# A hybrid decoder step: the opening's gate products and sends reordered, and one convolution cut into taps

## The chip, the cores and the metric

The program runs on one core of a Trainium2 chip. The metric is the device time of one execution in microseconds, the median of several runs. Five engines work side by side: TensorE (PE, with its weight loads PEld), VectorE (DVE), ScalarE (ACT), GpSimd (POOL) and SyncE (SP), which here only issues DMAs. Each engine runs its own instructions in order, and they wait for each other on semaphores.

## The reference, cut to what matters

One inference step of a decoder trunk with two layers (an even one and an odd one) for a prompt of 2048 tokens and 8 samples of 4 new tokens. All of it is float32, and the model dimension is 1024. The even layer holds four gated DeltaNet heads (A) and four retention heads (B):

```python
def even_layer(x, norm_g, w_in, conv_w, a_log, dt_bias, a_norm, b_norm, w_out, s_delta, conv_buf, s_ret):
    h = rms_norm(x, norm_g)
    aq, ak, av, az, ab, aa, bq, bk, bv, bg = split_cols(h @ w_in, EVEN_SPLITS)
    qkv, conv_new = causal_conv(jnp.concatenate([aq, ak, av], -1), conv_buf, conv_w)
    aq, ak, av = split_cols(jax.nn.silu(qkv), (W_A, W_A, W_A))
    aq = l2_norm(heads(aq, H_A)) * HEAD_DIM ** -0.5
    ak = l2_norm(heads(ak, H_A))
    beta = jax.nn.sigmoid(ab)
    g = -jnp.exp(a_log) * jax.nn.softplus(aa + dt_bias)
    o_a, s_delta_new = gated_delta_chunked(aq, ak, heads(av, H_A), g, beta, s_delta)
    ...
def causal_conv(x, buf, w):          # four taps along the tokens
    xp = jnp.concatenate([buf, x], axis=1)
    y = xp[:, 0:L] * w[0]
    for j in range(1, CONV_W):
        y = y + xp[:, j:j + L] * w[j]
```

`ab` and `aa` are the gate logits, four columns each. The odd layer (forgetting attention and windowed attention, with caches) and the final projection are not touched.

## The kernel before

The stages follow one another, each in a block of its own that ends with a barrier over all engines: `opening`, `heads_A`, `heads_B`, the output projection, the odd layer, `finish`.

**The opening** loads x in 17 tiles (16 of 128 tokens and one of the 32 sample tokens) into six slots. Even tiles are issued by SP, odd ones by POOL; from the seventh on, a tile's load waits until the tile six earlier has been turned by PE (`x_turned`) and squared by ACT (`squared`). PE turns each tile in two halves of four transposes into PSUM; DVE copies the left half to `xT` (L326), and ACT squares the tile (L354) and copies the right half (L356). DVE's fifth pass also waits for the gate weights (`gw_loaded`) and scales them (L333). PE's program holds the gate products between the tiles: `gate_strip(n)` (L286) multiplies the 32 gate columns by 512 tokens in 8 matmuls and writes PSUM partitions 32n to 32n+31; strips 0 to 2 stand before tiles 6, 10 and 14, strip 3 behind the last tile, and behind it 8 small matmuls for the samples (L308). From the sums of squares ACT makes the reciprocal root (L359, L361), DVE spreads it on diagonals (L337), PE multiplies these by ones (L313, L315), and DVE and ACT copy the result to `rstd` (L340, L366).

SP's order behind the tiles is: four loads of the first head's weights (L401), ten small vectors (L249), then four sends of `xT` to DRAM (`x_kept`, L254; each waits for the copies of its tokens). It ends with waits for the vectors and the weights, but not for the sends: their semaphores `x_sent[n]` are waited for in `heads_A`, by DVE.

**heads_A** begins with DVE scaling `xT` for runs of 520 tokens (`scale_tokens`, L607, eight instructions each). POOL mixes halves of it (`mix_group`, L497 and below) and PE makes the products (`product`, L469), both behind `x_ready[n]`.

Each head then computes q, k, v and a gate by products in 8 groups, and the convolution follows on DVE (`convolve`, L977 and L979), one run of 520 tokens at a time. The last run of the values stands inside the first of the head's five inverses. An inverse (`gi` 0 to 3 for four tiles of 128 tokens each, then one for the samples) is a chain between three engines: DVE prepares masked decay matrices (L1096 to L1112), PE multiplies (L868), DVE takes the results (`take`, L1155 to L1158) and ACT copies others (`copy_product`, L1292). DVE's `others()` (L1124 to L1135) stands behind the second `take`. The last product of an inverse is copied by ACT to `WK`. From the second inverse on, PE and ACT also carry the state of the tiles before (`recur` on PE, L805 to L813, and `keep_u`, `keep_o` on ACT, L1296 and L1300). At the head of each inverse ACT takes three exponentials (L1313 to L1316); in the first it goes on with two Silus, of the last run of the values (`soft_values(1)`, L1239) and of the gate (`soft_gates(1)`, L1233). Going from exponentials to Silus and back needs a table load on ACT each time.

Of the kernel before, what the change touches and what calls it, by code (L numbers as in the profile page):

```python
# [23 lines left out]
KT = D_MODEL // P  # L24
# [173 lines left out]
def opening(nc, k, io):  # L198

    with ExitStack() as c:  # L200
# [8 lines left out]
        s = {n: sem(n) for n in names}  # L209
# [29 lines left out]
        @block.sync  # L239
        def _(sp):  # L240
            sp.dma_start(k.pack, io.c_pack).then_inc(s["const_loaded"], 16)
            for t in range(0, TILES + 1, 2):
                load_tile(sp, t)
                if t == 4:
                    sp.dma_start(conv_rows[0:24, :], io.state_delta_conv[0].rearrange("b r c -> (b r) c")).then_inc(s["rows_loaded"], 16)
                    sp.dma_start(conv_rows[24:28, :], io.conv_w[0]).then_inc(s["rows_loaded"], 16)
            load_weights(sp, k, io, ("A", 0), s["w_loaded"])
            for dst, src in vectors:
                sp.dma_start(dst, src).then_inc(s["vec_loaded"], 16)  # L249
            for n in range(NG):  # L250
                t = slice(2 * GW * n, 2 * GW * (n + 1))
                for copied in ("left_copied", "right_copied"):
                    sp.wait_ge(s[copied], min(TILES + 1, -(-2 * GW * (n + 1) // P)))
                sp.dma_start(k.x_kept[:, :, t], k.xT[:, :, t]).then_inc(k.x_sent[n], 16)  # L254
            sp.wait_ge(s["vec_loaded"], 16 * len(vectors))
            sp.wait_ge(s["w_loaded"], 64)

# [15 lines left out]
        @block.tensor  # L273
        def _(pe):
            def turn_rows():
                pe.wait_ge(s["rows_loaded"], 32)
                for j in range(12):
                    last = pe.transpose(k.ps[7][:, j * 28:(j + 1) * 28], conv_rows[:, j * P:(j + 1) * P], k.c("ident")[0:28, 0:28])
                last.then_inc(s["rows_turned"], 1)

            def gate_strip(n):
                pe.wait_ge(s["gw_scaled"], 1)
                for copied in ("left_copied", "right_copied"):
                    pe.wait_ge(s[copied], 4 * n + 4)
                for j in range(KT):
                    pe.matmul(k.ps[4][32 * n:32 * n + 32, :], gw[:, j, :], k.xT[:, j, n * 512:(n + 1) * 512], start=(j == 0), stop=(j == KT - 1))  # L286

            pe.wait_ge(s["const_loaded"], 16)
            for t in range(TILES + 1):
                n = width(t)  # L290
                if t % 4 == 2 and t > 4:
                    gate_strip(t // 4 - 1)
                pe.wait_ge(x_loaded[t % SLOTS], 16 * (t // SLOTS + 1))
                for half, copied in ((0, "left_copied"), (1, "right_copied")):
                    if t >= 2:
                        pe.wait_ge(s[copied], t - 1)
                    for j in range(4):
                        kk = 4 * half + j
                        last = pe.transpose(k.ps[2 * (t % 2) + half][:, j * P:j * P + n], xrow[0:n, t % SLOTS, kk * P:(kk + 1) * P],
                                            k.c("ident")[0:n, 0:n])  # L300
                    last.then_inc(s["x_turned"], 1)
                if t == 8:
                    turn_rows()
            gate_strip(3)
            pe.wait_ge(s["left_copied"], TILES + 1)
            pe.wait_ge(s["right_copied"], TILES + 1)
            for j in range(KT):
                last = pe.matmul(k.ps[5][0:32, 0:TS], gw[:, j, :], k.xT[:, j, T:NT], start=(j == 0), stop=(j == KT - 1))  # L308
            last.then_inc(s["gates_made"], 1)

            pe.wait_ge(s["diag_made"], 1)
            for n in range(4):
                pe.matmul(k.ps[n], k.c("ones"), diag[:, 4 * n:4 * n + 4, :].rearrange("p t n -> p (t n)"), start=True, stop=True).then_inc(s["spread"], 1)  # L313
            pe.wait_ge(s["rows_copied"], 1)
            pe.matmul(k.ps[7][:, 0:TS], k.c("ones")[0:TS, :], diag[0:TS, TILES, 0:TS], start=True, stop=True).then_inc(s["spread"], 1)  # L315
# [89 lines left out]
NG = NT // (2 * GW)  # L405
# [67 lines left out]
def mix_group(pool, k, s, w, mix, g):  # L473
# [19 lines left out]
        return  # L493
    if mix.fresh and q == 0:
        if mix.scaled:
            pool.wait_ge(mix.scaled[n], 1)
        pool.tensor_tensor(k.xT[:, low, t2], k.xT[:, high, t2], k.xT[:, low, t2], ALU.subtract).then_inc(s["x_mixed"], 1)  # L497
        pool.wait_ge(s["x_mixed"], n + 1)
    if g:
# [103 lines left out]
def scale_tokens(dve, k, n, scaled):  # L603

    t = slice(2 * GW * n, 2 * GW * (n + 1))
    for j in range(KT):
        last = dve.scalar_tensor_tensor(k.xT[:, j, t], k.xT[:, j, t], k.g_even[:, j:j + 1], k.rstd[:, t], ALU.mult, ALU.mult)  # L607
    last.then_inc(scaled[n], 1)


def heads_A(nc, k, io):

    with ExitStack() as c:
# [322 lines left out]
        def _(dve):  # L936
            d = Order(dve, s["dve_order"])
            seen = 0
            for h in range(H):
# [20 lines left out]
                    dve.tensor_copy(convo[:, 3:27].rearrange("p (b r) -> p b r", r=3),  # L960
                                    raw[:, m, 3 + T:].rearrange("p (b r) -> p b r", r=7)[:, :, 4:7]).then_inc(s["conv_kept"], 1)

                def convolve(m, n):

                    done = LAST * h + (NG if m == 2 else 0) + n + 1
                    dve.wait_ge(s["taken"], 5 * done - (m != 0))
# [4 lines left out]
                    if n == NG - 1:  # L971
                        parts.append((Q[:, m, T:NT].rearrange("p (b l) -> p b l", l=L),
                                      lambda j: raw[:, m, 3 + T:].rearrange("p (b r) -> p b r", r=7)[:, :, j:j + L]))
                    for j in range(4):
                        for out, src in parts:
                            if j == 0:
                                last = dve.tensor_scalar(out, src(0), cw[:, m, 0:1], None, ALU.mult)  # L977
                            else:
                                last = dve.scalar_tensor_tensor(out, src(j), cw[:, m, j:j + 1], out, ALU.mult, ALU.add)  # L979
                        d.after(last)  # L980
                    if n == NG - 1 or (m, n) == (2, NG - 2):
                        dve.engine_nop().then_inc(s["conv_done"], 1)

                def take_rows(m):
# [99 lines left out]
                for gi, (t0, ng, w) in enumerate(groups):  # L1084
# [13 lines left out]
                    dve.tensor_tensor(v3(DT), v3(X0), mask(pre + "not_causal"), ALU.subtract).then_inc(s["exp_in"], 1)  # L1098
                    if gi == 0:
                        keep_rows(2)  # L1100
                        convolve(2, NG - 1)
                    dve.wait_ge(s["exp_out"], base(h, "exp_out") + 3 * gi + 2)
                    d.after(dve.tensor_tensor(v3(A), v3(X1), repeat(hcol[0:w, 3, ti:ti + ng], 2, w), ALU.mult))
                    dve.wait_ge(s["grams"], base(h, "grams") + 2 * gi + 1)
# [35 lines left out]
                    def take(todo):  # L1140
# [8 lines left out]
                        if step < last_step:  # L1149
                            next_state(step)  # L1150
                            step += 1

                    hmask = lambda n, half: repeat(k.c(n)[0:w, 0:w], 1, len(half))
                    made = lambda bank, h2, half: place(bank, h2)[0:w, 0:len(half) * w].rearrange("p (g n) -> p g n", n=w)
# [49 lines left out]
        def _(act):  # L1204
            made = 0
            for h in range(H):
# [103 lines left out]
                for gi, (t0, ng, w) in enumerate(groups):  # L1310
# [3 lines left out]
                    act.wait_ge(s["exp_in"], base(h, "exp_in") + 2 * gi + 2)  # L1314
                    act.activation(DT[0:w, 0:ng * w], DT[0:w, 0:ng * w], ACT.Exp).then_inc(s["exp_out"], 1)
                    act.activation(g_exp[:, 0:ng * w], g_row[:, t0:t0 + ng * w], ACT.Exp).then_inc(s["exp_out"], 1)  # L1316
                    if gi == 0:
                        soft_values(1)
                        soft_gates(1)
                    f = gi % 2  # L1320
                    step, last_step = (2 * G * (gi - 1), 2 * G * gi) if gi else (-20, -20)
                    if w != P:
# [3 lines left out]
                    else:  # L1326
# [4 lines left out]
                        for dst in (None, N2, N4, N, None, NTr, None, NTr, None, NTr, None):  # L1331
# [4 lines left out]
                            if step < last_step:  # L1336
                                follow(step)
                                step += 1
                        copy_product(WK[f], -1.0)
                        for rest in range(step, last_step):  # L1340
                            follow(rest)
                        continue
# [1661 lines left out]
```

## Time and profile before

| | |
|---|---|
| median of three runs | 4230.87 us (4230.01 to 4239.61) |
| the profiled execution | 4243.91 us, span 4242.1 us |
| PE busy | 3866.5 us (91% of the span) |
| DVE, ACT, POOL busy | 1868.6, 1038.7, 999.6 us |
| opening | from 0 to about 76.6 us |
| the first inverses of the four heads A | near 218, 464, 710 and 960 us |

Start times count from the start of the span. A timeline row gives start, duration, engine, line, operation, what it writes and reads, the count of merged instructions, and in brackets the idle time of its engine before it with what ended it. PEclk is the granted clock of TensorE, 1.00 for 2.4 GHz and 0.50 for 1.2 GHz.

### The profile page before, as it was taken

How to read it: one execution, taken by the hardware profiler on the slowest of the kernel's cores; microseconds unless marked ns; L12 is line 12 of the kernel's file. 1: busy time of each engine (PE TensorE's matmuls, PEld its weight loads, DVE VectorE, ACT ScalarE, POOL GpSimd, SP SyncE). 2: the span in 40 equal slices, each digit the busy share in tenths (PEclk: the TensorE clock that was granted, in tenths of full speed). 3: DMA queues.
4: the chain of work that ended last, by engine and by line, in shares of the span. 5: the costliest groups of instructions: out<-in, count | busy, mean ns of one | idle time of the engine just before them, and what ended most of it. 6: DMA issues, size and time to landing. Idle time of an engine off the chain costs nothing. (4 is left out here: it accounts for less than half of the span.)

```text
span 4242.1 us, 65078 instructions
## 1 busy us (share of the span) xinstructions
PE 3866.5 (91%) x25639; PEld 2915.7 (69%) x25639; DVE 1868.6 (44%) x4362; ACT 1038.7 (24%) x1793; POOL 999.6 (24%) x508
## 2 busy tenths in 40 slices
PE   6889899898899998898999999999999997988987
PEld 3787777788678776455787878787887884443443
DVE  3775656657223323223534353525243354444442
ACT  3333324333211122111323232222223231000111
POOL 3201000010445433003523334241525320000000
PEclk8999999999899999999999999999999998998997
DMA  6305132240616645420201010102021026888886
GB/s 208 117 6 137 36 97 76 30 138 6 200 23 200 176 107 189 128 84 14 51 21 41 21 41 20 41 23 61 3 63 41 23 101 213 271 303 300 276 285 225
DMA packets 274027, 465.94 MB, mean 110 GB/s; under 512 B 22473, under 2 KB 158542, under 8 KB 268986
## 3 DMA queue, kind: packets, MB, share of 16 engines
q1 hardware_dynamic: 214046, 264.58, 21.5%
q10 hardware_dynamic: 48528, 152.06, 10.6%
q0 software_dynamic: 11152, 45.13, 3.0%
q8 instruction: 207, 3.39, 0.3%
q14 instruction: 94, 0.77, 0.1%
HBM read 390.70 MB, written 137.99 MB: 125 GB/s over the span
## 5 line engine op out<-in xcount | busy, mean ns | idle before, releaser
L469 PE MATMUL ps<-xT,big 128*128 128x260 f32 x2688 | 642.7, 389 | 41.5 <-DVE xT L607 16.0
L469 PEld LDWEIGHTS ps<-xT,big 128*128 128x128 f32 x2688 | 518.2, 194 | 131.8 <-issue 27.2
L521 POOL TENSOR_TENSOR rstd<-xT,rstd 128x1040 f32<-128x1040 f32 x96 | 230.8, 2404 | 768.6 <-PE ps L469 768.5
L2591 PE MATMUL ps<-o_words,big 128*128 128x512 f32 x512 | 289.5, 654 | 26.7 <-DVE xT L2745 13.9
L503 POOL TENSOR_TENSOR rstd<-xT 128x1040 f32<-128x1040 f32 x96 | 229.3, 2389 | 254.0 <-PE ps L469 253.9
L2058 PE MATMUL ps<-vtok,wt 128*128 128x128 f32 x1696 | 239.4, 281 | 35.0 <-DVE wt L2219 34.7
L508 POOL TENSOR_TENSOR rstd<-xT,rstd 128x1040 f32<-128x1040 f32 x96 | 261.9, 2728 | 7.5
L2058 PEld LDWEIGHTS ps<-vtok,wt 128*128 128x128 f32 x1696 | 210.7, 193 | 48.8 <-DVE wt L2219 47.9
L1767 PE MATMUL ps<-big,wout 128*128 128x416 f32 x640 | 226.8, 517 | 18.9 <-DMA big<-scr_o 18.9
L469 PE MATMUL ps<-rstd,wmix 128*128 128x260 f32 x1024 | 239.8, 384 | 0.0
L2688 DVE STREAM_TRANSPOSE big<-rstd 128x512 f32<-128x512 f32 x312 | 207.1, 691 | 60.9 <-DMA rstd<-in_cache_fox_k 50.9
L553 DVE TENSOR_TENSOR big<-held,ps 128x260 f32<-128x260 f32 x192 | 81.6, 425 | 329.6 <-PE ps L469 329.5
L469 PEld LDWEIGHTS ps<-rstd,wmix 128*128 128x128 f32 x1024 | 194.3, 191 | 37.7 <-issue 10.1
L1767 PEld LDWEIGHTS ps<-big,wout 128*128 128x128 f32 x640 | 122.6, 192 | 122.5 <-issue 102.9
L483 POOL TENSOR_TENSOR wmixA<-big 128x512 f32<-128x512 f32 x8 | 12.7, 1592 | 741.1 <-DMA big<-in_w_in_even 572.4
L534 ACT COPY big<-ps 128x260 f32<-128x260 f32 x112 | 42.0, 375 | 570.2 <-PE ps L469 570.2
L2281 ACT ACTIVATE sc<-sc,stat 128x512 f32<-128x512 f32 (+11 forms) x108 | 113.4, 1050 | 195.0 <-DVE stat L2180 194.9
L469 PE MATMUL ps<-rstd,big 128*128 128x260 f32 x640 | 153.6, 383 | 0.0
L2015 PE MATMUL ps<-big 128*128 128x512 f32 (+3 forms) x320 | 148.8, 547 | 3.5 <-DVE vtok L2148 3.5
L2565 PEld LDWEIGHTS ps<-vring,big 128*4 128x4 f32 x2496 | 43.2, 87 | 155.0 <-issue 140.1
L543 DVE TENSOR_TENSOR held<-held,ps 128x260 f32<-128x260 f32 x64 | 27.2, 425 | 272.3 <-PE ps L469 272.3
L2565 PE MATMUL ps<-vring,big 128*4 128x128 f32 x2496 | 123.8, 293 | 25.2 <-issue 18.0
(501 smaller groups left out, 7176.6 us busy)
## 6 DMA issues: line engine op xcount, KB each, us to landing
rstd<-in_cache_fox_k SPq DMA_DIRECT2D x256, 256.0 KB, 4.2
vring<-in_cache_fox_v ACTq DMA_DIRECT2D x240, 256.0 KB, 4.7
out_win_k_sample<-in_cache_win_k ACTq DMA_DIRECT2D x8, 4088.0 KB, 29.2
out_win_v_sample<-in_cache_win_v ACTq DMA_DIRECT2D x8, 4088.0 KB, 42.4
grp<-sums_kept SPq DMA_DIRECT2D x56, 520.0 KB, 4.3
big<-in_w_in_odd SPq DMA_DIRECT2D x32, 512.0 KB, 6.8
o_words<-scr_o POOLq DMA_DIRECT2D x8, 2048.0 KB, 11.3
third<-sums_kept SPq DMA_DIRECT2D x28, 520.0 KB, 3.6
```

The costliest lines, as they stand in the source:

```text
L469: last = pe.matmul(bank[:, 0:GW], a[:, j, :], b[:, j, :], start=(j == 0 and i < 4), stop=(j == 3), skip_group_check=(i > 3))
L503: pool.tensor_tensor(mix.ta, k.xT[:, low, t2], k.xT[:, low, t1], ALU.add).then_inc(s["t_mixed"], 1)
L508: pool.tensor_tensor(mix.tb, k.xT[:, high, t2], mix.ta, ALU.subtract).then_inc(s["t_mixed"], 1)
L521: pool.tensor_tensor(mix.tc, k.xT[:, high, t1], mix.ta, ALU.subtract).then_inc(s["t_mixed"], 1)
L553: last = dve.tensor_tensor(out, x, y, ALU.add)
L1767: last = pe.matmul(k.ps[at % 4][:, 0:CH], wout[:, j, m * P:(m + 1) * P], o[:, n % 2, j, :], start=(j == 0), stop=(j == KT - 1))
L2015: last = pe.matmul(out[:, 0:n], q, Q[:, 1, j * P:j * P + n], start=True, stop=not diag)
L2058: last = pe.matmul(k.ps[6 + i % 2][:, 0:P], wt[:, at % 2, jj * P:(jj + 1) * P], values(u, i, ch, jj), start=(ch + jj == 0), stop=(final an ...
L2281: act.activation(row, row, ACT.Exp, bias=stat[:, i % 3, 0:1], accum_out=stat[:, i % 3, 1:2]).then_inc(s["exp_done"], 1)
L2565: last = pe.matmul(k.ps[4][32 * hh:32 * hh + L, 0:P], weights[:, L * hh:L * hh + L], rows[:, hh * P:(hh + 1) * P], start=first, stop=final)
L2591: last = pe.matmul(k.ps[7], wout[:, unit, j, :], o[:, j, :], start=(j == 0), stop=(j == KT - 1))
L2688: dve.transpose(kt[:, at % 2, p % PAGES, :], kring[:, it % RING, :]).then_inc(s["k_turned"], 1)
```

## The change

In the opening the gate products leave the tile loop: all 32 of them stand behind the last tile, with the four strips inside the loop over the contraction. SP sends the first run of `xT` before the weights, the other three behind them, and the small vectors last. In `heads_A` `scale_tokens` counts its semaphore up after four and after eight instructions; PE's first product waits for one and POOL's mix for two. The last values' convolution, which stood in one piece ahead of the first inverse's decay matrices, is cut into its four taps, one behind each of the first four `take` calls. On ACT the two Silus move from behind the exponentials of the first inverse to behind its last copy.

```diff
@@ opening, SP
-            load_weights(sp, k, io, ("A", 0), s["w_loaded"])
-            for dst, src in vectors:
-                sp.dma_start(dst, src).then_inc(s["vec_loaded"], 16)
-            for n in range(NG):
+            def send(n):
                 t = slice(2 * GW * n, 2 * GW * (n + 1))
                 for copied in ("left_copied", "right_copied"):
                     sp.wait_ge(s[copied], min(TILES + 1, -(-2 * GW * (n + 1) // P)))
                 sp.dma_start(k.x_kept[:, :, t], k.xT[:, :, t]).then_inc(k.x_sent[n], 16)
+
+            send(0)
+            load_weights(sp, k, io, ("A", 0), s["w_loaded"])
+            for n in range(1, NG):
+                send(n)
+            for dst, src in vectors:
+                sp.dma_start(dst, src).then_inc(s["vec_loaded"], 16)
             sp.wait_ge(s["vec_loaded"], 16 * len(vectors))
             sp.wait_ge(s["w_loaded"], 64)
@@ opening, PE
-            def gate_strip(n):
-                pe.wait_ge(s["gw_scaled"], 1)
-                for copied in ("left_copied", "right_copied"):
-                    pe.wait_ge(s[copied], 4 * n + 4)
-                for j in range(KT):
-                    pe.matmul(k.ps[4][32 * n:32 * n + 32, :], gw[:, j, :], k.xT[:, j, n * 512:(n + 1) * 512], start=(j == 0), stop=(j == KT - 1))
-
             for t in range(TILES + 1):
                 n = width(t)
-                if t % 4 == 2 and t > 4:
-                    gate_strip(t // 4 - 1)
...
-            gate_strip(3)
+            pe.wait_ge(s["gw_scaled"], 1)
             pe.wait_ge(s["left_copied"], TILES + 1)
             pe.wait_ge(s["right_copied"], TILES + 1)
+            for j in range(KT):
+                for n in range(4):
+                    pe.matmul(k.ps[4][32 * n:32 * n + 32, :], gw[:, j, :], k.xT[:, j, n * 512:(n + 1) * 512], start=(j == 0), stop=(j == KT - 1))
@@ mix_group, scale_tokens
-            pool.wait_ge(mix.scaled[n], 1)
+            pool.wait_ge(mix.scaled[n], 2)
...
-    last.then_inc(scaled[n], 1)
+        if j % 4 == 3:
+            last.then_inc(scaled[n], 1)
@@ heads_A, DVE
-                def convolve(m, n):
+                def convolve(m, n, taps=range(4)):
...
-                    for j in range(4):
+                    for j in taps:
...
-                    if n == NG - 1 or (m, n) == (2, NG - 2):
+                    if j == 3 and (n == NG - 1 or (m, n) == (2, NG - 2)):
                         dve.engine_nop().then_inc(s["conv_done"], 1)
...
                     if gi == 0:
                         keep_rows(2)
-                        convolve(2, NG - 1)
+                    taps_left = list(range(4)) if gi == 0 else []
...
                         if step < last_step:
                             next_state(step)
                             step += 1
+                        if gi == 0 and taps_left and len(halves) == 2:
+                            j = taps_left.pop(0)
+                            convolve(2, NG - 1, (j,))
@@ heads_A, ACT
-                    if gi == 0:
-                        soft_values(1)
-                        soft_gates(1)
...
                         copy_product(WK[f], -1.0)
+                        if gi == 0:
+                            soft_values(1)
+                            soft_gates(1)
```

## Rows read from the trace of the kernel before

**Rows 1.** The page, busy time by engine.
```profile
PE 3866.5 (91%) x25639; PEld 2915.7 (69%) x25639; DVE 1868.6 (44%) x4362; ACT 1038.7 (24%) x1793; POOL 999.6 (24%) x508
```

**Rows 2.** Timeline of the opening, all engines.
```profile
16.26 1.07 ACT L354 ACTIVATE junk<-xrow 128x1024 f32<-128x1024 f32 x1
...
17.77 1.08 ACT L354 ACTIVATE junk<-xrow 128x1024 f32<-128x1024 f32 x1
...
24.20 1.06 ACT L354 ACTIVATE junk<-xrow 128x1024 f32<-128x1024 f32 x1 [4.78 <-DMA xrow<-in_x_prompt]
...
48.27 7.05 PE L286 MATMUL ps<-xT,gw 128*32 128x512 f32 x16
...
59.44 0.24 ACT L356 COPY xT<-ps 128x128 f32<-128x128 f32 x1
...
64.48 10.49 SPq L254 DMA_DIRECT2D x_kept<-xT  x4
...
65.60 3.70 PE L313 MATMUL ps<-xrow,pack 128*128 128x512 f32 x8
...
71.57 0.17 DVE L344 COPY big<-ps 32x32 f32<-32x32 f32 x1
...
76.58 1.38 DVE L952 COPY cw_head<-conv_cols 128x4 f32<-128x4 f32 x3 [4.84 <-PEq L152]
```

**Rows 3.** Windows: PE, PEld, DVE, ACT, POOL busy, PEclk, DMA share, GB/s.
```profile
46.00:65.00 19.00, 18.18 (x91) 7.86 (x90) 5.85 (x7) 12.21 (x24) 0.00 (x0) 1.00 0.76 119
65.00:89.00 24.00, 8.04 (x20) 4.26 (x18) 14.75 (x23) 1.07 (x2) 7.61 (x4) 0.65 0.97 355
```

**Rows 4.** DMA issues to landing: tile 7 (issued at 13.41), first and last send.
```profile
xrow<-in_x_prompt POOLq DMA_DIRECT2D x1, 512.0 KB, 13.1
...
x_kept<-xT SPq DMA_DIRECT2D x1, 2080.0 KB, 7.4
...
x_kept<-xT SPq DMA_DIRECT2D x1, 2080.0 KB, 19.7
```

**Rows 5.** Timeline of the last stage, PE: two of four strips, two steps.
```profile
4231.06 0.39 PE L2612 MATMUL ps<-o_words,osample 128*32 128x256 f32 x2
...
4231.27 0.39 PE L2612 MATMUL ps<-o_words,osample 128*32 128x256 f32 x2
```

**Rows 6.** Timeline of the first head's first inverse, DVE.
```profile
219.62 0.62 DVE L977 TENSOR_SCALAR big<-raw,cw_head 128x488 f32<-128x488 f32 x2
220.28 2.74 DVE L979 SCALAR_TENSOR_TENSOR big<-raw,cw_head,big 128x488 f32<-128x488 f32 x6
223.06 0.69 DVE L1103 TENSOR_TENSOR big<-grp,hcol 128x512 f32<-128x512 f32 x1
...
229.23 0.42 DVE L1155 COPY big<-ps 128x256 f32<-128x256 f32 x1 [1.77 <-PE ps L868]
...
230.77 0.69 DVE L1124 TENSOR_TENSOR big<-ps,hcol 128x512 f32<-128x512 f32 x1
...
235.16 0.42 DVE L1156 TENSOR_TENSOR grp<-grp,ps 128x256 f32<-128x256 f32 x1 [0.59 <-PE ps L868]
236.06 0.87 DVE L1156 TENSOR_TENSOR grp<-grp,ps 128x256 f32<-128x256 f32 x2 [0.47 <-PE ps L868]
```

**Rows 7.** Timeline of the same stretch, ACT.
```profile
223.10 0.64 ACT L1239 ACTIVATE big<-big 128x520 f32<-128x520 f32 x1 [1.06 <-DVEq L982]
...
247.48 0.38 ACT L1292 ACTIVATE grp<-ps 128x256 f32<-128x256 f32 x1 [0.39 <-PE ps L900]
...
247.88 1.28 ACT L1313 ACT_TABLE_LOAD   x1
...
250.75 0.24 ACT L1296 COPY u<-ps 128x128 f32<-128x128 f32 x1
```

**Rows 8.** Windows of PE alone: busy, PEclk, DMA share, GB/s.
```profile
125.00:127.00 2.00, 0.00 (x0) 1.00 0.59 239
...
225.00:229.00 4.00, 3.68 (x17) 0.50 0.00 0
```

## The prediction

> **What bounds the kernel now.** I read the page's busy times first: TensorE is busy for 91% of the span [rows 1]. That share is of no use here, because the change touches no product of the big stages. It touches two places where PE is idle or is held by others, so each was read by itself: the timeline of the opening, then that of the first inverse of a head.
>
> In the opening [rows 2] the reader is to see three ends. The last tile is copied by ACT at 59.7. PE's spread of the root (L313) starts at 65.6, DVE's last copy ends at 71.7. But the next stage starts only at 76.6, with 4.8 us of idle DVE before it: SP's four sends take from 64.48 to 74.97 to issue, and SP must leave the block too. So SP's queue sets the end, and 1.6 us pass between its last instruction and the next stage. The sends take so long because the DMA engines are full: their share is 0.97 from 65 to 89, at 355 GB/s [rows 3], and the landings grow from 7.4 us for the first send to 19.7 us for the last [rows 4]. They come out in the order of issue, one behind the other. The last lands at about 89, inside the next stage, and nobody waits for it at the barrier.
>
> In the first inverse [rows 6, 7] DVE is the bound from 219.6: four taps of the convolution end at 223.06, then come L1103 and what PE waits for. ACT sits idle beside it.
>
> **The opening, part by part.** *Gate products.* A strip of 8 products takes 7.05 us at the full clock, 16 instructions of 0.43 us [rows 2]. Three strips leave the tile loop. Behind it the four strips run in one loop, each step of it in four different column groups. The trace has this form already: in the sample projection two strips read one tensor and two another, and each of the two pairs begins a new step every 0.21 us, for 256 columns [rows 5]; that is 0.42 us for 512, as long as one strip takes alone. 16 steps make 7 us instead of 28; at half the clock 14 us.
>
> *Tile loop.* What is left paces itself by ACT: 1.51 us a tile [rows 2]. Tile 6 isn't there before 24.2 (ACT waited 4.78 us for it) and tile 7 lands at 13.4 + 13.1 = 26.5 [rows 2, 4]; both loads were issued long before and don't move. From 26.5, nine steps of 1.51 bring the sample tile to 40.1 and its copy to 41.4 instead of 59.7. Gates end at 41.4 + 7 + 0.6 for the samples = 49. The root needs 65.6 - 59.7 = 5.9 us from the last copy, 47.3, so the gates hold the spread: 49 + 6.1 (from 65.6 to 71.7) gives 55 for DVE's last copy, 16 us earlier than before; with PE at half the clock about 66 (7 more for the gates, 4 for the spread).
>
> *SP's queue.* It is no longer compute that matters but what SP waits for. The sample tile's load is issued when tile 10 is squared, at 31 + 1.1 = 32.1, and `send(0)` behind it; data flow from about 33.7, as 1.1 us passed before the sends' data came up. From then on the engines have the same work as before between 46 and 89: 19 us at a share of 0.76 for weights and vectors, and 24 us at 0.97 for the sends, 14.4 + 23.3 = 37.7 us of full engines [rows 3]. Before, only the first 14.4 had to be over at the barrier. Now the vectors stand **behind** all four sends in the queue, and SP waits for them, so the block waits for nearly the whole 37.7: until 33.7 + 37.7 = 71.4. With 1.6 us the next stage starts at 73.0, not 76.6: **3.6 us gained**, of 13 that an earlier start seems to offer. That the weights come behind `send(0)` costs nothing, they land by about 55. The later vectors are wanted in later stages only.
>
> The Trainium skill bears on this (DMA: Bandwidth & Descriptors, section Queues, rings and completion order): each DMA engine consumes the descriptors of a ring in order, and a completion mark lands only after that engine's earlier writes. The growing landings agree [rows 4]. By that rule a vector spread over all engines can't overtake a send, and the sum is the 73.0 above; without it, were small transfers to pass, the stage could start at about 64.
>
> *Two counts in `scale_tokens`.* PE's first product may start some 3 us earlier, but the second waits for POOL's mix, which needs all eight: nothing. It is idle time that PE has anyway.
>
> **The first inverse, for each of four heads.** *Removed:* from 219.62 to 223.06, 3.4 us ahead of L1103 [rows 6]; the exponential that L1103 needs is there at 219.6. *Added:* taps behind four takes. The first costs 0.66, the others 0.91 each (2.74 / 3) [rows 6]. The first fits in the 1.77 us of idle before L1155 at 229.23. The second stands between the second take and `others()`, where DVE runs without a gap to 234.6: 0.91 on the path. The third meets 0.59 us of idle before 235.16: 0.35. The fourth stands after the take at 236.06, whose next instruction follows at once: 0.9 less what the third has already pushed, about 0.55. Together 1.8, bounds 0 (all covered) and 3.4 (none).
>
> *Clock.* PE is idle for 5.9 us before this inverse and then works at 0.50 until 229 [rows 8]. With the change the idle time is 2.5 us. After a gap of 2.4 us around 126 the granted clock had stayed at 1.00 [rows 8], so I take it to stay. Of 3.68 us of busy PE at half clock at most half could be saved, 1.8 us; DVE's four instructions lie in between, and I take 1.3. If the clock falls all the same: 0.
>
> So the last copy to `WK` comes 3.4 + 1.3 - 1.8 = 2.9 us earlier: it ends at 245.0, not 247.86.
>
> *Moved:* the two Silus. Before, they lay in ACT's idle time (1.06 us before L1239, more behind it): free. Now they stand between the last copy and the next inverse's exponentials: a table load of 1.28, the Silus (223.10 to 224.27) 1.17, and the load back of 1.28: 3.7 us where one load of 1.28 stood [rows 7]. Exponentials then start at 245.0 + 3.7 = 248.7; before at 247.88 + 1.28 = 249.16. Behind them DVE's L1103 waits, and `keep_u` at 250.75, for which PE's `recur` stands in front of the second inverse's products. So of 2.9 us **0.4 us** are left for each head, **1.6** in all. If the clock stays low it becomes a loss of 0.9 for each head.
>
> **Sum.** 3.6 + 1.6 = 5.2 us against the profiled 4243.9 (span 4242.1 and 1.8 around it), 0.12%. The profiled run is 13 us above the median; taken from the median, 4230.9 - 5.2 = **4226**. A measurement of this kernel can tell about 0.3%, 12.7 us, from no change.
>
> **Rivals.**
>
> *The vectors don't hold the block.* If they land before the sends are through, SP leaves when it has issued its last vector. The last send could be taken 14 us before it lands, as before (74.97 against 89), so at about 57, and no compute is in the way after 55: the stage starts between 59 and 73. I take 64, since the vectors must still be issued. Gain 12.6, with the inverses 14: 4217. For it: nothing in the rows shows a small transfer behind a big one. Against: the order of the sends. Chance 0.14.
>
> *The inverse's whole cut is gained.* Taps all in idle time, full clock: the copy to `WK` ends 4.7 us earlier, the exponentials 2.2; times four 9, with the opening 12.4: 4218. For it: the chain has idle time in most takes, but not at `others()`. 0.08.
>
> *The two Silus become the bound (slower).* If taps cost 3.4 and the clock stays low, nothing is gained before `WK`, and the exponentials start 2.4 us later in each head. While PE waits for `keep_u` it may drop its clock once more, costing another 1.3. That is 10 to 15 us against 3.6: 4238 on the average. It decides from the point at which the inverse's first part gains less than 2.4 us. 0.14.
>
> *The strips don't run side by side.* Then gates take 28 us, end at 70, and DVE's last copy comes at 76: the opening ends at 77.5, nothing gained, 4230. Rows 5 speak against it. 0.04.
>
> *The forecast:* 0.60, its own range 4220 to 4235.
>
> **How the numbers follow.** The first two rivals lie around the bound of 0.3% (4218.2); I count 0.13 of their 0.22 as beyond it, and 0.03 of the forecast: faster 0.16. Of the Silus' case 0.05 passes 4243.6, mostly with an opening that gains nothing: 0.05 slower. The rest, 0.79, is the same. The range reaches from the first rival, 4214 with a little from the taps, to the middle of the third, 4238.
>
> **What would show it.** Right: the next stage begins at about 73 with DMA engines full until just before and none of the sends' traffic behind it; DVE's last copy in the opening at about 55, 15 us or more before the end; gate products in steps of 0.43 us. In each head L1103 follows `keep_rows`, four pairs of tap instructions lie behind takes, and ACT shows two table loads with Silus between the last L1292 and L1313. Wrong: an opening that ends before 68 (vectors not held) or after 76 (weights or strips slower), the second inverse starting over 1.5 us earlier than before counted from L1096 of the first, or over 1 us later.

## The result, and the profile after

| | kernel before | changed kernel |
|---|---|---|
| median of 20 runs each, side by side | 4232.31 us (4224.04 to 4239.81) | 4246.41 us (4234.99 to 4258.63) |
| ratio, 95% interval | | 1.0033 (1.0024 to 1.0042) |
| the profiled execution | 4243.91 us, span 4242.1 | 4246.95 us, span 4245.2 |

The change makes the kernel 14 us slower (10 to 18). The forecast was 5 us faster, with 4238 as the upper end of the range: wrong in sign, and outside the range. The two profiled executions differ by 3 us only, because that of the kernel before lay 12 us above its median. So below, stages are compared and not whole spans, over several profiles of each kernel.

The page of the changed kernel, busy time by engine, answers to [rows 1]:

```profile
PE 3860.8 (91%) x25639; PEld 2929.0 (69%) x25639; DVE 1864.7 (44%) x4362; ACT 1037.9 (24%) x1793; POOL 998.2 (24%) x508
```

It shows little: the same counts of instructions, and busy times within half a per cent. Where engines wait, and where the clock falls, can't be seen in sums over the whole span.

**The opening.** The timeline of the changed kernel, in order of time, answers to [rows 2]:

```profile
42.68 9.40 PE L304 MATMUL ps<-xT,gw 128*32 128x512 f32 x64 [2.33 <-ACT xT L354]
...
46.92 0.22 PEld L304 LDWEIGHTS ps<-xT,gw 128*32 128x32 f32 x4 [0.63 <-issue]
...
48.47 0.13 PEld L304 LDWEIGHTS ps<-xT,gw 128*32 128x32 f32 x4 [0.29 <-issue]
...
49.38 7.64 SPq L251 DMA_DIRECT2D x_kept<-xT  x3
...
57.07 7.03 SPq L258 DMA_DIRECT2D g_odd<-in_norm_odd  x1
...
58.47 0.17 DVE L342 COPY big<-ps 32x32 f32<-32x32 f32 x1
...
64.15 5.28 SPq L258 DMA_DIRECT2D b_norm<-in_b_norm  x1
69.47 1.28 SPq L258 DMA_DIRECT2D vec<-in_a_norm  x1
...
73.88 0.40 SPq L258 DMA_DIRECT2D pages_col<-in_page_table  x1
...
77.30 1.38 DVE L951 COPY cw_head<-conv_cols 128x4 f32<-128x4 f32 x3 [18.66 <-PEq L152]
```

And the windows (columns as in [rows 3]) of the stretch in which weights, sends and vectors flow:

```profile
33.00:50.00 17.00, 13.43 (x97) 7.42 (x99) 6.21 (x8) 12.66 (x26) 0.00 (x0) 0.78 0.96 244
50.00:75.00 25.00, 6.54 (x46) 2.80 (x38) 2.07 (x5) 1.07 (x2) 0.00 (x0) 0.72 0.88 286
...
33.70:71.40 37.70, 19.27 (x136) 9.52 (x134) 8.25 (x12) 13.11 (x26) 0.00 (x0) 0.77 0.99 297
...
71.40:76.00 4.60, 0.00 (x0) 0.00 (x0) 0.00 (x0) 0.00 (x0) 0.00 (x0) 0.50 0.15 8
```

The four strips do run side by side: four weight loads every 0.85 us at first and every 0.43 us at full clock, 9.4 us for 64 products. DVE's last copy of the block comes at 58.5, 13 us earlier than before. But the next stage starts at 77.30, where it started at 76.58. DVE has been idle for 18.66 us, and what it waits for is SP: the first vector's issue takes 7 us and the second's 5.3, because they stand in the queue behind three sends. The other eight follow from 69.47 on and take 4.8 us to issue, most of it with the engines nearly empty (a share of 0.15 from 71.4 to 76). The last of the ten is out at 74.28, and SP waits another 1.6 us for it to land.

**The first inverse.** Timeline of the first head, DVE, answers to [rows 6]:

```profile
219.71 0.69 DVE L1102 TENSOR_TENSOR big<-grp,hcol 128x512 f32<-128x512 f32 x1
...
224.04 0.62 DVE L976 TENSOR_SCALAR big<-raw,cw_head 128x488 f32<-128x488 f32 x2
...
226.75 0.88 DVE L978 SCALAR_TENSOR_TENSOR big<-raw,cw_head,big 128x488 f32<-128x488 f32 x2
...
231.70 0.88 DVE L978 SCALAR_TENSOR_TENSOR big<-raw,cw_head,big 128x488 f32<-128x488 f32 x2
...
233.61 0.88 DVE L978 SCALAR_TENSOR_TENSOR big<-raw,cw_head,big 128x488 f32<-128x488 f32 x2
```

ACT in the same stretch, answers to [rows 7]:

```profile
245.37 0.38 ACT L1294 ACTIVATE grp<-ps 128x256 f32<-128x256 f32 x1 [0.29 <-PE ps L899]
245.77 1.28 ACT L1241 ACT_TABLE_LOAD   x1
247.06 0.64 ACT L1241 ACTIVATE big<-big 128x520 f32<-128x520 f32 x1
247.60 0.62 ACT L1235 ACTIVATE big<-big 128x520 f32<-128x520 f32 x1
248.24 1.28 ACT L1315 ACT_TABLE_LOAD   x1
249.54 0.63 ACT L1315 ACTIVATE grp<-grp 128x512 f32<-128x512 f32 x1
...
251.11 0.24 ACT L1298 COPY u<-ps 128x128 f32<-128x128 f32 x1
```

PE in front of the second inverse, and then windows of PE alone (busy, PEclk, DMA share, GB/s):

```profile
248.14 0.39 PE L808 MATMUL ps<-big,S 128*128 128x128 f32 x2
251.41 0.49 PE L811 MATMUL ps<-u,big 128*128 128x128 f32 x2 [2.88 <-ACT u L1298]
```
```profile
222.00:223.00 1.00, 1.00 (x5) 0.50 0.00 0
...
249.00:251.00 2.00, 0.00 (x0) 1.00 0.00 0
251.00:252.00 1.00, 0.59 (x4) 1.00 0.00 0
252.00:253.00 1.00, 0.65 (x5) 0.62 0.00 0
253.00:254.00 1.00, 1.00 (x6) 0.50 0.03 8
254.00:255.00 1.00, 1.00 (x7) 0.50 0.00 0
```

The taps stand where they were forecast, and the last copy to `WK` ends at 245.75 (245.0 forecast). Then ACT loads the table for Silu, runs two Silus and loads the table back, 3.79 us in all. PE has meanwhile done all that it could of the next inverse and stands still for 2.88 us, until ACT has copied `u`. The clock is at 1.00 while PE stands, and goes to 0.50 soon after PE has begun again. The second inverse then runs at half clock until 255.7.

The kernel before, profiled once more, has a gap of 0.41 us at this place and no fall of the clock (timeline, then windows of PE alone):

```profile
252.20 0.49 PE L812 MATMUL ps<-u,big 128*128 128x128 f32 x2 [0.41 <-ACT u L1296]
```
```profile
252.00:254.00 2.00, 1.37 (x8) 1.00 0.00 0
```

**By stages.** This table is worked out from the ACT rows of the timelines, one profile for each figure. "Stage" is the start of the next stage after the opening. "Heads" runs from there to ACT's first transfer in `heads_B`. "Inverses" is the sum over the four heads, from the first exponential of the first inverse to that of the samples' inverse. "Outside" is heads less inverses. "Rest" runs from the end of heads to the end of the span; nothing in it differs between the kernels.

| kernel | stage | heads | inverses | outside | rest |
|---|---|---|---|---|---|
| before; again | 76.6; 79.5 | 1031.0; 1029.6 | 436.9; 437.0 | 594.1; 592.6 | 3134.5; 3119.9 |
| opening alone | 77.7 | 1029.8 | 436.6 | 593.2 | 3133.8 |
| changed; again | 77.3; 78.3 | 1042.0; 1040.6 | 443.2; 442.5 | 598.8; 598.1 | 3125.9; 3123.1 |
| heads' part alone | 76.6 | 1038.0 | 440.1 | 597.9 | 3132.5 |
| vectors first (below); again | 64.3; 63.6 | 1035.4; 1044.0 | 441.1; 442.4 | 594.3; 601.6 | 3132.2; 3122.6 |
| vectors first, old heads (below) | 64.9 | 1031.5 | 437.2 | 594.3 | 3134.6 |

"Rest" varies by 15 us from run to run with no order in it, so a single span proves nothing here.

### The profile page after: what moved, and what is told of

Read it like the earlier page. It is cut to its first block and busy times, and to the rows that moved or that the text cites. A ratio compares the mean times of both kernels' runs of the same rounds, so it can differ in the third digit from the quotient of the medians.

```text
span 4245.2 us, 65082 instructions
## 1 busy us (share of the span) xinstructions
PE 3860.8 (91%) x25639; PEld 2929.0 (69%) x25639; DVE 1864.7 (44%) x4362; ACT 1037.9 (24%) x1793; POOL 998.2 (24%) x508
## 6 DMA issues: line engine op xcount, KB each, us to landing
out_win_k_sample<-in_cache_win_k ACTq DMA_DIRECT2D x8, 4088.0 KB, 29.4
```

## The experiments

Two theories stood at the start. **A:** the loss is made in front of the second inverse: the Silus and two table loads hold `u`, PE stands for 2.9 us, and its clock falls. **B:** the loss comes from the opening (its sends delay later transfers) or from the taps on DVE. Each ratio is against runs of the kernel before on the same chip, with its 95% interval.

**Each part alone.** The first run has only the diff's hunks for the opening, gates and `scale_tokens`, the second only those for `convolve` and the Silus.

> The opening's part alone (sends, gate products, the two counts of the scaling), with the heads' first inverses as before. Theory A (the loss is in the first inverses: the two Silus with their table loads stand before the second inverse, and TensorE's clock falls while it waits): next stage begins at 77.3 as in the changed kernel against 76.6, time within 2 us of before, ratio 1.000. Rival B (the opening carries the loss, for instance by what the moved transfers do to the stage behind it): 8 to 14 us slower, ratio 1.002 to 1.003.

Measured: 1.0009 (1.0000 to 1.0018), next stage at 77.7: 4 us slower, between the two theories.

> The heads' part alone (taps behind the takes, Silus behind the last copy), with the opening as before. Theory A: second inverses of the four heads start 0.3 us late to 0.9 and take 1.1 to 1.6 us longer than 26.6, 7 us in the heads and 7 to 14 us in all slower than before, ratio 1.002 to 1.003. Rival B: within 4 us of before.

Measured: 1.0015 (1.0006 to 1.0024). The heads' part costs 6 us (3 to 10), at the lower edge of what A expected. The opening's part costs at most 8 us and may cost nothing; in the profiles its stage starts 0.4 us later on average (77.6 over seven profiles with the changed opening, 77.1 over five with the old one).

**The Silus between the copies of the first inverse,** where ACT is idle:

```diff
-for dst in (None, N2, N4, N, None, NTr, ...):
+for i, dst in enumerate((None, N2, N4, N, None, NTr, ...)):
     ...
+    if gi == 0 and i == 3:
+        soft_values(1)
+    if gi == 0 and i == 5:
+        soft_gates(1)
     ...
 copy_product(WK[f], -1.0)
-if gi == 0:
-    soft_values(1)
-    soft_gates(1)
```

> The changed kernel, with the two Silus moved into ACT's idle times of the first inverse: the values' behind its third pair of copies, the gate's behind the fourth, so that the table load back to exponentials alone stands before the second inverse. Theory A: exponentials of the second inverse start 2.5 us earlier than in the changed kernel, TensorE's gap before it shrinks from 2.9 us to under 1, its clock stays at 1.00 there and the second inverse takes 26.6 us again: 3.6 to 4.1 us in each head, 15 us faster than the changed kernel and 4 to 9 us faster than before, ratio 0.998 to 0.999. Rival C (the taps among the takes are what costs, or the Silus block the copies as much as they did the exponentials): no faster than the changed kernel by more than 4 us, ratio above 1.002.

Measured: 0.9988 (0.9978 to 0.9998), with heads of 1023.8 us and inverses of 424.6: 18 to 19 us less in the inverses than in the changed kernel. The same with the opening of the kernel before:

> The opening of the kernel before, the taps inside the first inverse, the Silus between the copies of that inverse. Theory: the first inverses take about 27 us instead of 30, the second ones 26.6, the four together 12 us less than before, and the whole time is 8 to 13 us under the kernel before (ratio 0.9975). Rival: the shorter inverses let the clock fall at other places (the stretches between the heads grow by 1 to 3 us each, as single profiles suggested), and the whole time is within 5 us of the kernel before.

Measured: 0.9971 (0.9960 to 0.9981), heads 1024.0, inverses 424.2. ACT's timeline of this kernel in the first head:

```profile
230.37 1.28 ACT L1242 ACT_TABLE_LOAD   x1
231.66 0.64 ACT L1242 ACTIVATE big<-big 128x520 f32<-128x520 f32 x1
...
233.91 0.63 ACT L1236 ACTIVATE big<-big 128x520 f32<-128x520 f32 x1
...
242.06 0.38 ACT L1295 ACTIVATE grp<-ps 128x256 f32<-128x256 f32 x1 [0.28 <-PE ps L900]
242.47 1.28 ACT L1316 ACT_TABLE_LOAD   x1
243.76 0.63 ACT L1316 ACTIVATE grp<-grp 128x512 f32<-128x512 f32 x1
...
245.34 0.24 ACT L1299 COPY u<-ps 128x128 f32<-128x128 f32 x1
```

The Silus now lie in waits that ACT has anyway, the copies between them run with Silu's table loaded and need no load of their own, and one load of 1.28 stands behind the last copy, as in [rows 7]. The taps are the same as in the changed kernel. So B's second half falls: with the Silus out of the way the first inverses gain, some 13 us in four heads. Outside the inverses nothing is gained: 599.3 and 599.8 us in these two profiles, where the old heads have 592.6 to 594.3. The rival of the second run, stretches between the heads that grow, came true in this, and cost less than the inverses gained.

**PE kept busy in front of the second inverse,** by six products that nothing uses, with the Silus left where the change put them:

```diff
 recur(step)
+if gi == 1:
+    for _i in range(6):
+        pe.matmul(k.ps[2][:, 2 * P:4 * P], k.c("ident"), ones_256, start=True, stop=True)
 recur(step + 1)
```

> The changed kernel with six matmuls of constants (256 columns each, 0.43 us at the full clock) into an unused part of PSUM, put on TensorE where it waits for ACT's copy of u at the head of the second inverse; they add work that nothing uses. Theory A (the clock falls because TensorE waits there for 2.9 us): clock at 1.00 through the second inverse, 26.6 us instead of 27.7 to 28.25, 1.1 to 1.6 us less in each head, 5 us faster than the changed kernel; exponentials of the second inverse start as late as before. Rival (the second inverse is longer for another reason, such as ACT being behind): its length stays at 27.7 or more.

Measured: 0.9999 (0.9990 to 1.0008). All second inverses take 26.62 us, where they take 27.7 to 28.7 in all 20 of the five profiles that have the Silus behind the last copy. Timeline of PE (the six products are twelve instructions, ten of them in this view), and the windows behind it:

```profile
245.75 2.32 PE L842 MATMUL ps<-pack 128*128 128x256 f32 x10
248.37 0.49 PE L811 MATMUL ps<-u,big 128*128 128x128 f32 x2 [0.29 <-ACT u L1301]
```
```profile
250.00:252.00 2.00, 1.80 (x16) 1.00 0.04 8
252.00:254.00 2.00, 2.00 (x20) 1.00 0.01 4
```

PE must still wait for the same `u`, and the first inverses with the Silus take 29.4 to 31.0 us as before the filling, but with work in the wait the clock stays. This shows A for the second inverse: it is not the wait that costs, but the clock behind it. The whole gain, 14 us by the ratios, is larger than the 5 us expected and than the 5.9 that the four second inverses lost. In this profile the heads take 1028.9 us, the inverses 437.3 and the outside 591.6, as little as with the old heads; what the outside has to do with this gap is taken up at the heads' ends below.

**The vectors ahead of the last three sends:**

```diff
 load_weights(sp, k, io, ("A", 0), s["w_loaded"])
-for n in range(1, NG):
-    send(n)
 for dst, src in vectors:
     sp.dma_start(dst, src).then_inc(s["vec_loaded"], 16)
+for n in range(1, NG):
+    send(n)
```

> The changed kernel, with the ten small vectors issued ahead of the last three sends. Theory A (the barrier waits for the vectors, and these for the sends ahead of them in the queue): the opening ends with its compute, 58.6 + 1.6, or when SP has issued the last send, so the next stage begins at 60 to 62 instead of 77.3: 15 us faster than the changed kernel, ratio to before 0.999 to 1.000. Rival D (what is saved is waited for again, by DVE at the sends' semaphores or by the first products): the stage begins at 60 too, but less than 5 us of it is left at the first inverse, ratio 1.002 or more.

> The changed kernel with the vectors ahead of the last three sends once more. By its profile it should be some 9 us under the kernel before (13 us earlier start, less the 5 us that the inverses and the stretches between heads lose): ratio 0.998. If the earlier start is given back behind heads A: ratio 1.000 to 1.001 as in the first measurement, with the stretch from the end of heads A to the end of the span over 3130 us against some 3123 in the kernel before.

Measured: 1.0008 (0.9999 to 1.0017), and again 0.9996 (0.9986 to 1.0006). Timeline of the opening, SP and DVE:

```profile
57.16 0.40 SPq L256 DMA_DIRECT2D pages_col<-in_page_table  x1
57.65 4.95 SPq L251 DMA_DIRECT2D x_kept<-xT  x3
...
64.31 1.39 DVE L951 COPY cw_head<-conv_cols 128x4 f32<-128x4 f32 x3 [6.44 <-PEq L152]
```

The ten vectors are issued in 7.5 us (from 50.03 to 57.56) instead of 17.2, and the stage starts 13 us earlier: 64.31 and 63.57. By stages the kernel should then be some 4 us under the one before (13 earlier, 9.5 longer in the heads, see below); the second run agrees within its interval, the first lies 7 us above that. Neither expectation was met in full: the stage starts at 64 and not at 60 to 62, and the ratio of 0.998 lies just outside the second interval. In the second profile the heads took 1044.0 us, and "rest" was 3122.6: what is missing there went in the heads, not behind them. With the heads of the kernel before:

> The heads of the kernel before, the changed opening with the vectors sent ahead of the last three sends. Theory: the next stage begins at about 64, 13 us earlier than in the opening part alone, and nothing behind it depends on when it began, so the whole time is 11 to 14 us under the kernel before (ratio 0.997). Rival: the earlier start is given back, because the later stages wait for transfers or because the clock falls more often; then the ends of heads A come 11 us earlier but the whole time is within 5 us of the kernel before, as the run with the vectors first and the changed heads suggested.

Measured: 0.9982 (0.9974 to 0.9991), stage at 64.9. Eight us faster (4 to 11), of the 12 that the start shows. The earlier start arrives at the end for the most part, less than the 11 to 14 expected; the remaining 4 us are within what "rest" varies (3134.6 in this profile). So B's first half falls for this order of the sends; for the order of the changed kernel the interval of the opening alone leaves up to 8 us, of which its profile shows none behind the stage (heads 1029.8).

**Both mends,** and once more:

> The changed kernel with both edits: Silus in the chain's idle times, vectors ahead of the last three sends. Theory A (two separate losses, at the barrier and before the second inverse): they add up; next stage begins at 60 to 64, each first inverse 2 us shorter than before, 21 to 25 us faster than the changed kernel and 10 to 15 us faster than before, ratio 0.996 to 0.998. Rival D (time won early is given back in later stages, as the vectors' edit alone showed a stage that begins 13 us earlier and a total only 10 us shorter): no more than 5 us faster than before, ratio 0.999 or more.

> The kernel with both mends once more, on its own against the kernel before. If the two gains add up: 20 to 26 us under the kernel before (ratio 0.994 to 0.995), the next stage at 63 and the heads A over at 1084, 24 us earlier. If the first measurement of 15 us was typical: ratio 0.996 again, and the stretch from the end of heads A to the end of the span is some 8 us longer than in the kernel before.

Measured: 0.9964 (0.9950 to 0.9979) and 0.9962 (0.9949 to 0.9974); heads 1020.8 and 1022.8, stage at 63.1 and 65.0. That is 16 us under the kernel before by the ratios, 18 by the medians. The 20 to 26 expected of the second run were not reached, nor is its "rest" longer than before (3121.9).

**The two kernels profiled once more,** unchanged, for the table above:

> The kernel before, once more, for its stages. The profiled run of before lies 10 us above the median. Theory: heads A end at 1071 us within 2 us again, and the stages behind them take 3160 to 3165 instead of 3171. Rival: the heads A are 5 us or more shorter than in the first profile, and the stages behind are 3171 again.

> The changed kernel, once more, for its stages. Theory A: opening ends at 77 again, the second inverses of all four heads take 27.7 to 28.3 us, samples' inverse of the last head at 1079 within 2 us. Rival: these lengths differ from run to run by as much as they differ from before.

Measured: 4230.82 and 4243.76 us, one run each, 13 us apart, about as far as the medians. The stages repeat: the last samples' inverse begins 2 us later than in the first profile of the kernel before, and at the same time within 0.5 us in the two of the changed kernel, whose second inverses now take 27.97 to 28.65 us.

**The heads' ends.** The second inverses explain a part. Over five profiles with the heads changed (changed twice, heads' part alone, vectors first twice, not the run with PE kept busy) the inverses sum to 441.8 us and the outside to 598.2; over four with the old heads to 436.9 and 593.5. So 4.9 of the 9.5 us lie in the inverses (5.9 lost in the second ones, 1 gained in the others), and 4.7 outside, where no instruction differs. There PE stands for 2.42 us at each head's end, in every kernel that leaves this gap open, until ACT has copied `u` behind logarithms and roots, and each time the clock falls. What differs most plainly is when. Windows of PE alone at the first head's end, in the kernel before (PE goes on at 340.44) and in the changed one (at 341.93):

```profile
340.00:342.00 2.00, 1.25 (x7) 0.92 0.95 71
```
```profile
340.00:342.00 2.00, 0.07 (x1) 0.74 0.95 56
```

With the old heads the clock fell while PE stood in 5 of 16 heads' ends, and otherwise 0.8 to 1.9 us after PE had gone on; with the changed heads it fell while PE stood in 18 of 20, and in the other two within 0.1 us of PE going on. How long it then stays low differs too: one of the profiles with the changed heads, vectors first, has 594.3 us outside for all that. Four runs filled this gap like the other one:

```diff
 for rest in range(step, last_step):
+    if sample and rest == last_step - 1:
+        for _i in range(6):
+            pe.matmul(k.ps[2][:, 2 * P:4 * P], k.c("ident"), ones_256, start=True, stop=True)
     recur(rest)
```

> The kernel before, with six products that nothing uses in the gap of 2.4 us at each head's end in which PE waits for the copy of u behind the logarithms and roots. Theory (what the changed kernel loses outside the inverses is PE's clock behind this gap, which stays low for longer or shorter): the clock stays at full there, the stretches between the heads and the last tail come to the same length in all kernels, 133 to 137 us and 34 us, and the heads take 5 to 12 us less than the 1030.5 of the kernel before: ratio 0.997 to 0.999. Rival (the stretches differ for another cause, or the clock falls at the next gap anyway): stretches of 137 to 141 us as now, ratio 1.000.

> The changed kernel with the same six products at each head's end. Theory: the stretches between the heads are as long as in the kernel before with this filling, so that only the second inverses' loss of 5 to 6 us is left between the two: ratio to the kernel before 0.998 to 1.000. Rival: the stretches stay 1 to 2 us longer in each head than in the filled kernel before, and the whole time stays 10 to 14 us above that one.

> The changed kernel with both gaps filled: the one in front of the second inverse and the one at each head's end. If these two falls of the clock are the whole loss, it is as long as the filled kernel before, within 3 us, and its heads too. Rival: something else is lost in the heads, and it stays 5 us or more above.

> The kernel with the Silus between the copies and the vectors ahead of the last sends, and the head ends filled. Theory: the gains add up, 16 to 18 us of the mends and 5 to 12 of the filled gaps: ratio 0.993 to 0.995. Rival: the clock falls at the next gap, nothing more than the 0.996 of the two mends.

| head ends filled in | ratio | heads | inverses | outside |
|---|---|---|---|---|
| the kernel before | 0.9982 (0.9972 to 0.9993) | 1027.4 | 439.2 | 588.2 |
| the changed kernel | 1.0000 (0.9990 to 1.0009) | 1032.0 | 442.7 | 589.3 |
| the same, second gap filled too | 0.9965 (0.9951 to 0.9979) | 1020.8 | 434.5 | 586.3 |
| both mends | 0.9930 (0.9915 to 0.9945) | 1016.2 | 426.0 | 590.2 |

Windows of PE alone behind the first head's gap, six us each, of the changed kernel (24 instructions) and of the same with the gap filled (40):

```profile
342.00:348.00 6.00, 5.46 (x24) 0.52 0.94 125
```
```profile
343.00:349.00 6.00, 5.25 (x40) 0.97 0.93 132
```

Filled, the outside is 586 to 590 us in all four, old heads or new, in one profile each; the difference of 4.7 us is gone. So it was the clock behind this gap. Why it falls earlier with the changed heads is not shown. The second inverse's gap alone does not decide it: with the Silus between the copies that gap is gone, and the outside is 597.7 to 599.8 in four profiles. Yet in the run with PE kept busy in front of the second inverse the clock fell while PE stood in only 1 of 4 heads' ends, and the outside was 591.6, with this gap open. These 6.6 us, against 598.2, are most of what that run gained beyond the second inverses' loss. The expectation that the changed kernel with both gaps filled comes level with the filled kernel before was wrong: it is 7 us faster (4218.87 against 4226.30), since its first inverses, with nothing else lost, take 29.4 us in three of four heads, where those of the filled kernel before take 30.4 to 31.0. The last line is the best kernel of the study: 4206.82 against 4232.99 us, 26 us less by the medians and 23 to 36 us by the interval.

## Why the prediction was wrong, point by point

- **Gate products and tile loop: right.** Strips side by side in steps of 0.43 us, half clock at first as in the lower case. DVE's last copy at 58.5, between the 55 and the 66 forecast. Neither mattered.
- **SP's queue: the mechanism right, a term left out.** The vectors do wait behind the sends, and the full engines' work comes out as forecast: a share of 0.99 from 33.7 to 71.4, and 0.15 behind it. But the sum let the block end there. SP could issue the third vector only at 69.47, the last eight took 4.8 us to issue (4.6 in the kernel before, from 59.75 to 64.38, ahead of the sends), and the last needed 1.6 more to land. So SP was through at 75.9 instead of 71.4. The gain of 3.6 us became 0 (0.4 lost on average). The rule of the Trainium skill (DMA: Bandwidth & Descriptors, section Queues, rings and completion order) agrees as far as the trace goes: the last send, issued at 54.5, lands 18.5 us later, at 73, and the last vector behind it at 75.9; when the other vectors landed no row shows. The start at 64 of the rival in which vectors pass came only in the runs that issue them in front (63.1 to 65.0), and that is another mechanism.
- **Taps: right, and some 0.5 us cheaper than forecast.** In the profiled head the last `WK` copy ends at 245.75. The forecast's 245.0 has the full clock in it, which this head did not get; without its 1.3 us the sum gives 246.3. The taps gain in every run in which the Silus don't stand behind them.
- **Clock in the first inverse: half right.** It was taken to stay at 1.00 after a gap of 2.5 us. In the profile of the changed kernel it stayed in the third head, whose first inverse takes 29.43 us, and fell in the other three, which take 30.49 to 31.07 (the row 222:223 above is the first head's). By these two lengths it stayed in 10 and fell in 10 of the 20 first inverses of the five profiles with the heads changed. The lengths lie 1.1 to 1.6 us apart, so the price of 1.3 was right. The gain for each head was 0.17 us (30.30 to 30.13 on average), not 0.4.
- **Moved Silus: here the prediction failed.** The 3.7 us were right (3.79). What was left out is what stands behind: the forecast named `keep_u`, for which PE waits, and priced the wait as a shift of the exponentials alone. But before, PE waited for it for 0.4 us; now it is 2.9 us in which PE has nothing to do, and the clock falls in all 20 second inverses: 28.09 us instead of 26.62, 1.47 us each, 5.9 in all. The forecast knew the price (another 1.3 for each head, in its third rival), but tied it to slow taps and a low clock in the first inverse. Neither was needed: the Silus alone open the gap. (That rival's own terms, 10 to 15 us against 3.6, put its middle at 4240, not 4238.)
- **Not seen at all: the heads' ends,** 4.7 us. The forecast has no term for them.

Together: 0.4 + 9.5 = 10 us of the 14 (10 to 18) measured. What the heads' ends lose was shown by filling their gaps; why the clock falls earlier there with the changed heads, with the same instructions around, stays open. The last 4 us are not told apart from the spread of "rest".

## What to carry to other kernels

Before work is moved behind the last instruction of a chain, look at which engine waits next and how long it then stands idle: here a wait of 2.9 us on PE cost another 1.5 us through the clock in each head, where the first inverse in front of it had gained 0.17. Small loads that a barrier waits for belong ahead of large transfers that nobody waits for, and a table change belongs where its engine is already waiting for another. Where the profiles of one kernel differ by 15 us in stages that nobody touched, add up the stages that were touched, over several profiles.

## What the runs showed of the hardware

- The clock did not follow the length of the gap alone. A gap of 2.4 to 2.5 us left it at 1.00 around 126 us [rows 8] and in half of the first inverses, and it fell to 0.50 in the other half and at all heads' ends that were not filled; at the gap of 2.9 us in front of the second inverse it fell each time, mostly after PE had gone on. The Trainium skill (TensorE: Matmul & The Clock Gate, section What's actually happening) says that the count of products at the low clock at a kernel's start differs from run to run of the same kernel. The falls here lie in the middle of a kernel, and they too differ, 10 of 20, among like heads.
- Products that nobody needs, put into two kinds of gaps, made the changed kernel 28 us faster (4218.87 against 4246.41, in different comparisons; 0.9965 against 1.0033 of the kernel before's time).
- A change of ACT's table cost 1.28 us and nothing more: the Silu starts at 247.06, 0.01 us behind the load. The Trainium skill (ScalarE: Activation LUTs, section What ACT_TABLE_LOAD costs) gives the same 1.28 us and another 1.38 for draining the engine; no row here shows the second.
- The ten vectors, 4 KB the largest, took 17.2 us to issue behind three sends of 2 MB and 7.5 us ahead of them.
